# First MoE layer: a pair's tokens as rows fetched from DRAM by lists made on chip, in place of one-hot products

**Trace summary.** How to read it: one execution, slowest core, us unless ns; L and a number is a source line. 1 busy time by engine, 2 the same in 40 slices (tenths; PEclk the granted TensorE clock), 3 DMA queues, 4 the chain that set the end, 5 groups by cost and what they waited for, 6 DMA issues and landing times. The chain is left out here.

```text
span 3111.5 us, 35389 instructions
## 1 busy us (share of the span) xinstructions
PE 2432.8 (78%) x14539; PEld 1323.4 (43%) x14539; DVE 649.2 (21%) x1403; ACT 376.3 (12%) x667; POOL 109.8 (4%) x160
## 2 busy tenths in 40 slices
PE   7999565899888891894678878880749799785998
PEld 3333343444434340332443323330425577572776
DVE  2000235630000006002752000004142200253000
ACT  0000021211111110000411111110004000110000
POOL 0000001000000001000000000001010000000000
PEclk9999766899999995897989999995879899897999
DMA  7877500299999993775049999993321344421442
GB/s 264 300 290 285 192 12 23 92 419 423 423 423 423 422 377 108 270 264 190 7 163 422 422 423 423 423 403 108 123 78 41 114 150 149 143 82 61 149 149 81
DMA packets 179364, 724.54 MB, mean 233 GB/s; under 512 B 14501, under 2 KB 72742, under 8 KB 113489
## 3 DMA queue, kind: packets, MB, share of 16 engines
q1 hardware_dynamic: 164816, 676.24, 56.0%
q0 software_dynamic: 8672, 25.83, 2.8%
q10 hardware_dynamic: 5792, 21.32, 1.8%
HBM read 697.99 MB, written 23.25 MB: 232 GB/s over the span
## 5 line engine op out<-in xcount | busy, mean ns | idle before, releaser
L1597 PE MATMUL bank<-ring,arena 128*64 128x512 f32 x1632 | 379.0, 613 | 70.0 <-DMA ring<-moe_w_up 50.0
L433 PE MATMUL bank<-ring,actT 128*128 128x512 f32 x768 | 346.7, 605 | 26.5 <-DMA ring<-c_w_qkv 25.2
L532 PE MATMUL bank<-misc,arena 128*128 128x128 f32 (+1 forms) x342 | 64.4, 366 | 323.0 <-PEq L1823 130.4
L2006 PE MATMUL bank<-actT,ring 128*128 128x256 f32 x1408 | 311.1, 382 | 2.2 <-PEq L500 2.2
L2006 PEld LDWEIGHTS bank<-actT,ring 128*128 128x128 f32 x1408 | 270.1, 192 | 48.0 <-issue 11.5
L1365 PE MATMUL bank<-arena 128*64 128x512 f32 x1088 | 242.4, 598 | 23.3 <-ACT arena L1425 23.3
L1597 PEld LDWEIGHTS bank<-ring,arena 128*64 128x64 f32 x1632 | 115.7, 140 | 328.0 <-issue 216.3
L433 PEld LDWEIGHTS bank<-ring,actT 128*128 128x128 f32 x768 | 143.6, 192 | 229.0 <-issue 229.0
L532 PEld LDWEIGHTS bank<-misc,arena 128*128 128x128 f32 (+1 forms) x342 | 57.8, 193 | 333.9 <-issue 263.7
L1464 DVE TENSOR_TENSOR arena<-arena,bank 128x512 f32<-128x512 f32 x34 | 23.4, 687 | 813.5 <-ACT arena L1423 813.5
L1586 PEld LDWEIGHTS bank<-arena 128*128 128x128 bf16 x5280 | 160.1, 99 | 34.1 <-issue 29.2
(11 more groups left out here) (315 smaller groups left out, 1918.8 us busy)
## 6 DMA issues: line engine op xcount, KB each, us to landing
ring<-moe_w_gate SPq DMA_DIRECT2D x136, 1024.0 KB, 24.0
arena<-moe_w_down SPq DMA_DIRECT2D x136, 1024.0 KB, 21.3
ring<-ada_w SPq DMA_DIRECT2D x96, 1024.0 KB, 7.3
ring<-moe_w_up SPq DMA_DIRECT2D x68, 1024.0 KB, 24.0
actT<-moe_w_up SPq DMA_DIRECT2D x68, 1024.0 KB, 24.7
ring<-ffn_w SPq DMA_DIRECT2D x66, 1024.0 KB, 5.3
made_scratch<-arena ACTq DMA_DIRECT2D x34, 512.0 KB, 7.8
ring<-ab_w_in SPq DMA_DIRECT2D x14, 1024.0 KB, 8.0
```

What stands on the lines that cost most here:

```text
L433: mm = nc.tensor.matmul(self.bank[g % 6][:, :], lhsT(m, k), halves[k // 4][:, k % 4, :], start=(k == 0), stop=(k == KT - 1))
L532: mm = nc.tensor.transpose(self.bank[n][0:bw, q * P:(q + 1) * P], src(t)[:, k * bw:(k + 1) * bw], self.ident)
L1597: return self.nc.tensor.matmul(self.bank[j // 2][64 * i:64 * i + 64, :], xs[:, S * kt:S * kt + S], piece[:, k * DE:(k + 1) * DE], start=(k ...
L2006: mm = nc.tensor.matmul(bank[2 * (j % 2) + which][:, f * SEQ:(f + 1) * SEQ], w[:, k, f * P:(f + 1) * P], self.actT[:, k * T:k * T + SEQ], ...
```

**Old kernel.**

| what | kernel before |
|---|---|
| time, median of 3 runs | 3109.69 us |
| time of the profiled execution | 3113.34 us |
| its span | 3111.5 us |
| TensorE matmul busy | 2432.8 us (78%) |
| VectorE, ScalarE, GpSimd busy | 649.2, 376.3, 109.8 us |
| moved by DMA | 724.54 MB, mean 233 GB/s |
| gather matmuls, both layers | 5280, 164.5 us busy |
| mean granted TensorE clock | 0.896 of full speed |

**Task.**

```python
def hier_moe(z, w_grp, b_grp, w_rexp, b_rexp, w_gate, w_up, w_down):
    ...
    top_v, top_i = lax.top_k(e_sel, TOP_K_EXPERT)
    comb = g_w[:, None] * jax.nn.softmax(top_v, axis=-1)
    eid = grp[:, None] * EXPERTS_PER_GROUP + top_i.astype(jnp.int32)
    ...
    z_pad = jnp.concatenate([z, jnp.zeros((1, d), z.dtype)], axis=0)
    xs = z_pad[row_tok].reshape(n_blocks, MOE_BLOCK, d)

    def run(args):
        xb, e = args
        h = jax.nn.silu(xb @ w_gate[e]) * (xb @ w_up[e])
        return h @ w_down[e]

    ys = lax.map(run, (xs, blk_exp)).reshape(p_rows, d)
    out = jnp.zeros((n + 1, d), z.dtype).at[row_tok].add(ys * row_w[:, None].astype(z.dtype))
    return out[:n]
```

**Modification.** In the first MoE layer only (`FETCHED`), z is no longer split in three parts. ScalarE's queue stores each 128x1024 tile of z to a DRAM scratch instead. For each pair TensorE multiplies the one-hot matrices with two bfloat16 columns (the token's number within its tile, and the tile's first number); the result is the list of token numbers for the pair's 128 slots. VectorE writes the list as integers, and GpSimd issues an indirect DMA which brings 128 rows of 4 KB into `XR`. TensorE turns the rows by eight transposes into banks 2 and 3, in the place where the gather was, and ScalarE's copy to `XS` puts the columns in the order that the gather gave. A list is made about one pair ahead of the transposes that need its rows. The load of pair 0's last two pieces waits until the z stores have landed.

```diff
@@ -61,6 +61,8 @@
 OVB = 16
 MADE = (NE + OVB) * S
+FETCHED = (0,)
+XR, TID = ZP, ZP + D
 LAM_INIT = 0.8 - 0.6 * math.exp(-0.3)
 
...
@@ -123,7 +125,7 @@
     j, i = np.arange(P)[:, None], np.arange(P)[None, :]
     return np.concatenate([np.eye(P), (j < i) * 1.0, np.ones((P, P)), np.tile(np.arange(P), (P, 1)),
-                           np.full((P, P), 1.0 / P)], 1).astype(np.float32)
+                           np.full((P, P), 1.0 / P), j * 1.0], 1).astype(np.float32)
 
 
...
@@ -220,8 +223,9 @@
         self.mods = nc.dram_tensor("mods_scratch", (4 * 2 * 6 * D,), F32).ap()
         self.made = nc.dram_tensor("made_scratch", (MADE, D), F32).ap()
+        self.z_rows = nc.dram_tensor("z_scratch", (T, D), F32).ap()
         self.ex = [{n: ctx.enter_context(nc.semaphore(f"ex{l}_{n}")) for n in (
-            "picked", "gathered", "tokens", "used", "silu", "hidden", "turned", "hT", "made", "stored", "shifted", "tables")} for l in range(2)]
+            "picked", "gathered", "tokens", "used", "silu", "hidden", "turned", "hT", "made", "stored", "shifted", "tables", "z_stored", "named", "indexed", "fetched")} for l in range(2)]
         self.spare_in = [[ctx.enter_context(nc.semaphore(f"spare{l}_in{m}")) for m in range(R)] for l in range(2)]
         self.over_in = [[ctx.enter_context(nc.semaphore(f"over{l}_in{m}")) for m in range(2 * R)] for l in range(2)]
...
@@ -1171,9 +1175,14 @@
                 def part_0(t):
                     act.wait_ge(z_ready.sem, z_ready.at(t + 1))
+                    if layer in FETCHED:
+                        act.dma_start(self.z_rows[t * P:(t + 1) * P, :], z_t(t)).then_inc(self.ex[layer]["z_stored"], 16)
+                        return
                     nc.scalar.activation(part(0, t), z_runs(t), ACT.Copy).then_inc(first_part.up(), 1)
 
                 def part_1(t):
+                    if layer in FETCHED:
+                        return
                     act.wait_ge(rest_ready.sem, rest_ready.at(t + 1))
                     nc.scalar.activation(part(1, t), z_runs(t), ACT.Copy).then_inc(second_part.up(), 1)
...
@@ -1309,11 +1323,15 @@
         by_tile = lambda ap: ap.rearrange("p (t s) -> p t s", t=nt)
         pk = lambda i: A(PK + 128 * i, 128).bitcast(BF16)[:, 0:S * nt]
-        rank = lambda e: A(RS, (NE + n_ob + 2) * nt)[:, bass.ds(e * nt, nt)]
+        rank = lambda e: A(RS, (NE + n_ob + 6) * nt)[:, bass.ds(e * nt, nt)]
         home = [self.place[start + m][0] for m in range(R)]
         earlier = [self.place[start + m][1] for m in range(R)]
         spare = [self.actT[:, 0:SLOT], self.actT[:, SLOT:2 * SLOT], A(OVW, SLOT), A(OVW + SLOT, SLOT), A(0, SLOT), A(SLOT, SLOT)]
         slot = lambda m: self.ring[:, home[m] * SLOT:(home[m] + 1) * SLOT] if m < R else spare[m - R]
+
+        fetched = layer in FETCHED
+        IDS = A(TID, 8).bitcast(U32)[:, 0:1]
+        own, tile = A(TID + 8, 8).bitcast(BF16)[:, 0:1], A(TID + 16, 8).bitcast(BF16)
 
         def blocks(eng):
...
@@ -1333,10 +1351,27 @@
                     pe.wait_ge(self.over_in[layer][m], q * 16 + 16)
 
-                def gather_pair():
+                def gather_pair(p, first):
+                    if fetched:
+                        pe.wait_ge(sc["fetched"], p * 16 + (16 * first + 32))
+                        for k in range(KT):
+                            mm = nc.tensor.transpose(bank[2 + k // 4][:, (k % 4) * P:(k % 4 + 1) * P], dims(A(XR + 512 * (k // 4) + k % 4, 1), [4, P]), self.ident)
+                        mm.then_inc(sc["gathered"], 1)
+                        pe.wait_ge(sc["picked"], p + (first + 3))
+                        name_tokens()
+                        return
+                    pe.wait_ge(sc["picked"], p + (first + 2))
                     for i in range(2):
                         mm = self.gather_slots(nt, part, pk(i), bank[2 + i])
                     mm.then_inc(sc["gathered"], 1)
+
+                def name_tokens():
+                    for i in range(2):
+                        for t in range(nt):
+                            for n, col in enumerate((own, tile[:, t:t + 1])):
+                                mm = nc.tensor.matmul(bank[6][64 * i:64 * i + 64, 0:1], pk(i)[:, S * t:S * t + S], col,
+                                                      start=(t == 0 and n == 0), stop=(t == nt - 1 and n == 1))
+                    mm.then_inc(sc["named"], 1)
 
                 def pair(p, first, arrived):
...
@@ -1347,8 +1382,7 @@
                                 mm = self.gateup_tile(i, j, k, slot(2 * j + 1 - i), A(XS + 512 * i, 512))
                         mm.then_inc(sc["used"], 1)
-                    pe.wait_ge(sc["picked"], p + (first + 2))
-                    gather_pair()
+                    gather_pair(p, first)
                     pe.wait_ge(sc["hidden"], p + (first + 1))
                     for f in range(4):
...
@@ -1367,8 +1401,10 @@
                         mm.then_inc(sc["used"], 1)
 
-                pe.wait_ge(sc["picked"], 1)
-                gather_pair()
+                if fetched:
+                    pe.wait_ge(sc["picked"], 1)
+                    name_tokens()
+                gather_pair(0, -1)
                 with pe.Fori(0, PAIRS) as p:
                     pair(p, 0, main_arrived)
...
@@ -1388,6 +1424,8 @@
                 first = self.pair_sources(layer, 0)
                 for m in range(R, 2 * R):
+                    if m == 2 * R - 2 and fetched:
+                        sp.wait_ge(sc["z_stored"], 16 * nt)
                     load_main(m, first[m])
                 with sp.Fori(0, PAIRS - 1) as p:
...
@@ -1411,9 +1449,36 @@
                             sp.dma_start(view(m, k), src).then_inc(self.over_in[layer][m], 16)
 
+            @block.gpsimd
+            def _(pool):
+                def fetch(p, first):
+                    pool.wait_ge(sc["indexed"], p + (first + 1))
+                    pool.indirect_dma_start(A(XR, D), None, self.z_rows[:, :], bass.IndirectOffsetOnAxis(ap=IDS, axis=0)).then_inc(sc["fetched"], 16)
+
+                if fetched:
+                    pool.wait_ge(sc["z_stored"], 16 * nt)
+                    fetch(0, 0)
+                    fetch(0, 1)
+                if fetched:
+                    for p in range(PAIRS):
+                        fetch(p, 2)
+                    pool.wait_ge(sc["fetched"], 16 * (PAIRS + 2))
+                    pool.wait_ge(sc["tables"], 1)
+                    there = blocks(pool)
+                    for q in range(NOV):
+                        with pool.If(there > 2 * q):
+                            fetch(q, PAIRS + 2)
+                            pool.wait_ge(sc["fetched"], 16 * (PAIRS + q + 3))
+
             @block.scalar
             def _(act):
                 def take_tokens():
+                    if fetched:
+                        for g in range(2):
+                            ins = nc.scalar.activation(dims(A(XS + 4 * S * g, 1), [S, 4], [512, 2], [1, S]),
+                                                       dims(bank[2 + g][:, 0:1], [P, 4], [S, 2], [1, S]), ACT.Copy)
+                        ins.then_inc(sc["tokens"], 1)
+                        return
                     for i in range(2):
                         ins = nc.scalar.activation(A(XS + 512 * i, 512), bank[2 + i][:, :], ACT.Copy)
...
@@ -1458,15 +1523,32 @@
 
                 def pair(p, first):
-                    dve.wait_ge(sc["gathered"], p + (first + 1))
-                    picks(2 * p + (2 * first + 2))
+                    if fetched:
+                        index(p, first + 2)
+                        picks(2 * p + (2 * first + 6))
+                    else:
+                        dve.wait_ge(sc["gathered"], p + (first + 1))
+                        picks(2 * p + (2 * first + 2))
                     dve.wait_ge(sc["silu"], p + (first + 1))
                     V_.tensor_tensor(A(HH, 512).rearrange("p (j f q) -> p j f q", f=2, q=P), self.by_rows(A(SG, 512)),
                                      self.by_rows(bank[1][:, :]), ALU.mult).then_inc(sc["hidden"], 1)
 
+                def index(p, first):
+                    dve.wait_ge(sc["named"], p + (first + 1))
+                    V_.tensor_copy(IDS, bank[6][:, 0:1]).then_inc(sc["indexed"], 1)
+
+                if fetched:
+                    V_.tensor_copy(own, self.before_id)
+                    for t in range(nt):
+                        V_.memset(tile[:, t:t + 1], float(P * t))
                 picks(0)
                 V_.memset(A(YS, 1), 0.0).then_inc(sc["made"], 1)
                 V_.memset(A(YS + 1, 1), 0.0).then_inc(sc["stored"], 16)
+                if fetched:
+                    index(0, 0)
+                    picks(2)
+                    index(0, 1)
+                    picks(4)
                 pair(0, 0)
                 for t in range(nt):
```

More of the change, by code:

```diff
@@ L186, in __init__ @@
         self.actT = sb("actT", KT * T)
-        self.misc = sb("misc", 5 * P)
+        self.misc = sb("misc", 5 * P + 1)
```

(6 more changed lines are left out.)

**Outcome.** The edit cost 0.79% of the run time.

The changed kernel takes 3134.02 us (median of 4 runs, 3131.89 to 3134.83) against 3108.99 us before (4 runs, 3105.55 to 3112.51): a ratio of 1.0079 with a 95% interval of 1.0067 to 1.0091, or 25.0 us more. The profiled execution took 3134.83 us with a span of 3133.0 us. In the page and the views PE is TensorE's matmuls, PEld its weight loads, DVE VectorE, ACT ScalarE, POOL GpSimd; SPq, ACTq and POOLq are the DMA issues of SyncE, ScalarE and GpSimd.

The account below looks back on a forecast made before the run. The prediction took the first MoE layer to be bound by its weight transfers (DMA share 1.01 at 422 GB/s). It summed fetches 26, start +5, tail -3 and stage before -1 to +27 us: 3137 us, range 3125 to 3150.

Parts of the forecast that it names:

- the fetches: Steady pairs, first MoE layer: 20 fetches of 0.52 MB, 1.24 to 1.5 us each, cost 25 to 30 us, likeliest 26.
- The gather: First MoE layer's pairs: 5.77 us of TensorE work at full clock; removing it buys nothing while the DMA is full.
- The stores of z to DRAM: Before the experts: 2 MB of stores fall mostly where the DMA is idle and cost nothing.
- The start: Layer's start: list, issue and landing take about 14 us; six pieces land before a place is free, DMA idles 5 us.
- the landing: Layer's start: a fetch landed in 5.7 us unloaded; now it shares the DMA with weights, transposes and the copy.
- The tail: Last pair, bound by TensorE: its gather of 5.77 us shrinks to about 2, and some 3 us come back.
- The stage ahead of the experts: Before the experts: without the splitting of z in three parts, this stage ends about 1 us earlier.
- the main term: Steady pairs, first MoE layer: added DMA work of the fetches, 26 us, all on the path.
- The rival by which the fetches fit into the stream of weights for nothing: First MoE layer: fetches take no weight time, other savings give some 8 us: 3102 us; faster by over 0.2% had 0.06.

**Why the forecast time held, and which terms were off.**

**The main cause of the measured 25 us is that the change moves 0.52 MB more for each pair through a DMA that was full already.** A pair of the first MoE layer moved 13.1 MB at 422 GB/s in 31.0 us; with the fetched rows its period, from one pair's store of results to the next pair's, is 32.28 us. Plain loads of the same bytes, put into the kernel before with nothing else changed, gave a period of 32.30 us and 21.7 us in all; cutting the rows of 18 of the 20 fetches from 4 KB to 512 bytes gave 16.9 us back. The prediction said 1.24 to 1.5 us for a fetch and 26 us in all; it was 1.28 us on the period (1.31 us of the DMA engines' time). It counted all 20 fetches; the last one is issued behind the last pair's up products, and nothing waits for its rows, so 19 x 1.28 = 24.3 us. The plain loads measured 1.25 us each over the whole stretch, close to the 1.24 us of the bytes at 422 GB/s.

The Trainium skill says the same of the queues (DMA: Bandwidth & Descriptors, section "Issuing engines are not separate DMA queues"): transfers begun by different engines run on the same 16 DMA engines and interleave, and a second issuing engine saves only the time of the issue. With this the trace agrees: the weights, loaded by SyncE, took 529 us of the 16 engines' time with and without GpSimd's fetches, and the 26.2 us of the fetches come on top.

**The gather was free, as forecast.** The prediction held that 5.77 us of TensorE's work per pair buy nothing while the DMA is full. With seven eighths of it left out of every pair, the kernel before kept its period (31.01 us) and gained 2.6 us in all, at the layer's end. The stores of z to DRAM (2 MB) cost nothing either, as forecast: the stage that makes them became 0.8 us shorter.

**The start was forecast at +5 us.** The forecast was that the DMA runs out of free places, since the first tokens now wait for list, issue, landing, transposes and copy. It did: its share was 0.41 from 630 to 636 us, which is 3.6 us idle. From the list's first matmul to the first gate product it took 14.4 us (612.67 to 627.03), where 14 were estimated. (The 5.7 us from which the landing was estimated is no landing on an idle DMA: it is the median of eight fetches of results, issued 1.2 to 1.4 us apart. The first fetch of tokens took 9.1 us from its issue to the first transpose.) Two things that the forecast had not named pull in opposite directions. The first two fetches move 1 MB in front of the gap, which fills some 2.5 us of it (an estimate, their bytes at 422 GB/s). And the first gate products ran at a granted clock of 0.50 (1.2 GHz) up to 631 us, after TensorE had sat idle for 10.2 us; in the kernel before the clock was 1.00 from 620 us on, in the midst of the gather. So the first place came free 6.2 us after they began and not 3.9 us as before. That the size came out near is in part luck.

**What the tail gives back was over-estimated: this term of the sum missed.** The tail is the stretch from the last pair's gather, or its transposes, to its store. The prediction gave back 3 us there, as the gather of 5.77 us gives way to about 2 us of transposes and list; 0.6 us came back. The transposes and the list did take 1.8 us, and the way from the last up product to the turning of the hidden values became 2.3 us shorter (3.34 us for 5.61). It did not become shorter still because VectorE now waits for the next list, writes it and makes the next one-hot matrices (1181.80 to 1182.62 us) before the product of the hidden values. Then the down products took 8.78 us instead of 7.09, as the granted clock fell to 0.70 and then to 0.50 (1.2 GHz), and took most of it away again. With the gathers cut down in the kernel before, where the down products kept their 7.09 us, the same tail was 4.1 us shorter.

**The stage ahead of the experts was forecast at -1 us and gave 0.8.** VectorE and ScalarE no longer split z there (VectorE is busy 45.0 us in it instead of 60.3, ScalarE 6.2 instead of 21.9). Which of their instructions shortened it was not tested. The misses of the other terms nearly cancel: the fetches 24.3 for 26, the start 3.6 for 5, the tail -0.6 for -3, the stage ahead -0.8 for -1, in sum 26.5 for 27 us in the profiles, and 25.0 us between the medians. The mechanism of the main term is shown; that the sum came out so near is luck in part, as the tail alone was off by 2.4 us.

The rival by which the fetches fit into the stream of weights for nothing (3102 us) is out: plain loads of the same bytes, put into the kernel before alone, cost 21.7 us.

**What to carry to other kernels.**

Where the DMA share of a stage is 1.01, count bytes first: here an exchange that took work from a waiting engine and gave 4% more bytes to the DMA made the stage's period 4% longer. Before replacing a computed gather by a fetch, divide the stage's bytes per round by its period; if that is the rate at which the DMA is full, as 13.1 MB in 31.0 us were here, expect the fetch to cost at least its bytes at that rate. An indirect fetch and a plain load, both from GpSimd's queue, cost the same here. Rows of 512 bytes cost more than their bytes (0.38 us where 0.16 us are worked out), so small rows need a margin. At a stage's start and end the longest chain counts instead: there a round trip over DRAM, with 10.2 us of idle TensorE, took the place of a gather of 8.0 us, and the matmuls behind it began at the lower clock.

**What was not expected of the hardware.**

The granted clock did not follow TensorE's busy time. Over the same 400 us it was 1.00 with 357 us busy, 0.92 with 324 us, but 0.97 with 308 us, when the gathers were cut down. In the changed kernel one fall looks like this; the windows of a steady pair:

```profile
1116.00:1118.00 2.00, 1.07 (x21) 0.86 (x20) 0.89 (x4) 0.03 (x1) 0.46 (x1) 1.00 1.01 418
1118.00:1120.00 2.00, 0.66 (x4) 0.42 (x4) 0.63 (x2) 0.62 (x2) 0.50 (x1) 0.99 1.02 426
1120.00:1122.00 2.00, 1.98 (x6) 0.74 (x8) 0.00 (x0) 0.95 (x2) 0.00 (x0) 0.50 1.01 422
1122.00:1124.00 2.00, 2.00 (x8) 0.54 (x8) 0.00 (x0) 0.00 (x0) 0.00 (x0) 0.66 1.00 410
```

From 1116 to 1120 us TensorE is busy 1.07 and 0.66 of 2 us (transposes and list, then waits for ScalarE and VectorE), and in the next window the clock is at half, 1.2 GHz; the down products then took 8.72 instead of 7.09 us. One pair later the same transposes, list and waits stand (1147.79 to 1152.46 us), and the down products took 7.09 us with the clock at 1.00. So these waits alone do not decide it, and what does stays open. In the steady pairs the falls cost nothing that shows: with the plain loads, where the clock was 0.97, the period was 32.30 us, and in the changed kernel, where it was 0.92, it was 32.28 us. In a loop that is not bound by the DMA a fall should be time; that wasn't tried.
